# Start of a decoder block on eight cores: token blocks loaded ahead of the value tiles, and the splits, squares and products of the start put in another order

### What does this kernel compute?

```python
def rms_norm(x, g):
    xf = x.astype(jnp.float32)
    y = xf * lax.rsqrt(jnp.mean(xf * xf, axis=-1, keepdims=True) + EPS)
    return (y * g.astype(jnp.float32)).astype(x.dtype)

def hybrid_mixer(h, w_in, b_gate, b_forget, ...):        # h = rms_norm(x, mix_norm)
    z = jnp.einsum("btd,de->bte", h, w_in)
    (a_b, a_c, a_u, q, k, v, f_logit, c_val, c_gate, g_a, g_b, g_c) = split_columns(z)
    ...
    log_f = jax.nn.log_sigmoid(f_logit.astype(jnp.float32) + b_forget.astype(jnp.float32))
    o = forgetting_attention(q, k, v, log_f)
    ...
    return jnp.einsum("btd,de->bte", merged, w_o)

# x + hybrid_mixer(rms_norm(x)), then memory cross-attention, SwiGLU FFN and a last rms_norm
# x is 1024 tokens x 1024, float32; 16 heads of 64; FFN width 2816
```

### Which lines change?

The load queue takes x0, x1, tile 0, x2, tile 1, x3 to x7, and tile 2 only then (before, tile 2 stood between x3 and x4). The low parts of tiles 2 and 3 go from POOL to DVE. The high part of tile 0 is made by DVE, and the copy of the broadcast gain row by ACT. ACT's loop is written out: the squares of blocks 3 and 4 stand ahead of the high parts of blocks 2 and 3, and the splits of tiles 1 and 2 (`splits.before(T_F + 1 - AHEAD)`, with `AHEAD` 5 and the count begun at tile 1) stand ahead of the square of block 3. On PE two transposes stand ahead of each product of the forget tile.

```diff
--- before.py
+++ after.py
@@ -159,7 +159,7 @@
 
 def by_pool(n):
 
-    return n <= T_V[0] + 1
+    return n <= T_F
 
 
 POOL_TILES = [0]
@@ -577,7 +577,7 @@
             tiles = 0
             for b in range(TB):
                 sp.dma_start(xin[:, b, :], x[b * P:(b + 1) * P, :]).then_inc(x_loaded[b], 16)
-                if 1 <= b <= 3:
+                if 1 <= b <= 2:
                     load_tile(sp, tiles)
                     tiles += 1
             for n in range(tiles, T_USES):
@@ -615,7 +615,6 @@
 
             pool.wait_ge(n_ready, TB)
 
-            pool.wait_ge(w_lo_p, POOL_TILES[T_V[0] + 2])
             pool.memset(kb[:, :].bitcast(F32), 0.0).then_inc(rows_set, 1)
             pool.memset(qb[:, :].bitcast(F32), 0.0).then_inc(rows_set, 1)
             pool.wait_ge(rows_set, 2)
@@ -677,7 +676,7 @@
             for i, o in enumerate(halves(psum[0])):
                 last = pe.matmul(o, ones[0:1, :], u_flat[0:1, i * HALF:(i + 1) * HALF], start=True, stop=True)
             last.then_inc(gain_ps, 1)
-            keep_warm(5)
+            keep_warm(3)
             pe.wait_ge(const_done, 6)
 
             def norm_transpose(b):
@@ -845,18 +844,19 @@
             keep_warm(2)
             norm_transpose(1)
             keep_warm(5)
+            pe.wait_ge(gain_done, 1)
             first_keys(0)
             norm_transpose(2)
+            norm_transpose(3)
             first_forget_logits(0)
-            norm_transpose(3)
             norm_transpose(4)
             first_keys(1)
             norm_transpose(5)
+            norm_transpose(6)
             first_forget_logits(1)
-            norm_transpose(6)
-            first_forget_logits(2)
             norm_transpose(7)
             first_keys(2)
+            first_forget_logits(2)
             first_forget_logits(3).then_inc(f_done, 1)
             first_keys(3).then_inc(gemm_done, 2)
             values(0)
@@ -1105,20 +1105,31 @@
                 act.wait_ge(n_trans, b + 1)
                 rounded(act, window(b, HI), by_block(psum[2 + b % 2]), n_hi)
 
-            for b in range(TB + 1):
-                if b == 2:
-                    block_hi(b - 1)
-                for n in range(b + (b > 3), min(b + 1 + (b >= 3), TB)):
-                    act.wait_ge(x_loaded[n], 16)
-                    norm_square(act, n, xin[:, n, :], prob[:, 1, :])
-                if b == 1:
-                    splits.before(T_K[0] - AHEAD)
-                if b and b != 2:
-                    block_hi(b - 1)
-                if 2 <= b <= 3:
-                    splits.before(b - 1 - AHEAD)
-                if b == 4:
-                    act.dma_start(par[:, :], params).then_inc(par_in, 16)
+            def block_square(b):
+                act.wait_ge(x_loaded[b], 16)
+                norm_square(act, b, xin[:, b, :], prob[:, 1, :])
+
+            block_square(0)
+            block_square(1)
+            block_hi(0)
+            block_hi(1)
+            act.activation(prob[:, 0, :], psum[0][:, :], ACT.Copy).then_inc(gain_done, 1)
+            block_square(2)
+            act.wait_ge(w_hi_done, T_K[0] + 1)
+            splits.i = T_F
+            splits.before(T_F + 1 - AHEAD)
+            block_square(3)
+            block_square(4)
+            block_hi(2)
+            block_hi(3)
+            block_square(5)
+            block_hi(4)
+            block_square(6)
+            act.dma_start(par[:, :], params).then_inc(par_in, 16)
+            block_square(7)
+            block_hi(5)
+            block_hi(6)
+            block_hi(7)
             splits.before(0)
             act.wait_ge(const_done, 6)
             rounded(act, ident_r[:, :], ident[:, :], const_r)
@@ -1417,21 +1428,34 @@
                 v.wait_ge(n_hi, b + 1)
                 remainder(v, window(b, LO), by_block(psum[2 + b % 2]), window(b, HI), n_lo)
 
-            for b in range(TB + 1):
+            def block_scale(b):
+                if b >= 2:
+                    v.wait_ge(n_trans, b - 1)
+                if b == 0:
+                    v.wait_ge(gain_ps, 1)
                 if b == 2:
-                    block_lo(b - 1)
-                if b < TB:
-                    if b >= 2:
-                        v.wait_ge(n_trans, b - 1)
-                    if b == 0:
-                        v.wait_ge(gain_ps, 1)
-                    if b == 2:
-                        v.wait_ge(gain_done, 1)
-                    norm_scale(v, b, xn[:, b % 2, :], xin[:, b, :], prob[:, 0, :] if b >= 2 else psum[0][:, :])
-                    if b == 1:
-                        v.tensor_copy(prob[:, 0, :], psum[0][:, :]).then_inc(gain_done, 1)
-                if b and b != 2:
-                    block_lo(b - 1)
+                    v.wait_ge(gain_done, 1)
+                norm_scale(v, b, xn[:, b % 2, :], xin[:, b, :], prob[:, 0, :] if b >= 2 else psum[0][:, :])
+
+            block_scale(0)
+            block_scale(1)
+            v.wait_ge(w_loaded[raw_slot(T_K[0])], 16)
+            v.tensor_copy(weights(T_K[0])[HI], raw(T_K[0])).then_inc(w_hi_done, 1)
+            block_lo(0)
+            block_lo(1)
+            block_scale(2)
+            block_scale(3)
+            block_scale(4)
+            block_lo(2)
+            block_lo(3)
+            block_scale(5)
+            block_lo(4)
+            block_scale(6)
+            block_scale(7)
+            block_lo(5)
+            block_lo(6)
+            block_lo(7)
+
             def even_lo(g, half):
                 v.wait_ge(v_hi, 3 * g + half + 1)
                 b = slice(4 * half, 4 * half + 4)
```

### What does the profiler show before the change?

One profiled execution on the slowest core, in us unless ns is written; L12 is line 12 of the kernel. 1 busy time (PEld: TensorE's weight loads), 2 busy tenths in 40 slices (PEclk: granted clock), 3 DMA queues, 4 the chain that ended last, 5 costly groups with the idle time before them and its releaser, 6 DMA issues.

```text
span 597.6 us, 9317 instructions; the slowest of 8 cores (595.0 to 597.6 us)
## 1 busy us (share of the span) xinstructions
PE 579.9 (97%) x3640; PEld 508.9 (85%) x3640; DVE 499.0 (83%) x780; ACT 344.2 (58%) x445; POOL 36.1 (6%) x62
## 2 busy tenths in 40 slices
PE   8699999999999999999999999999999999999995
PEld 5699898998998998989989898888658987888884
DVE  4667789896996896887878999899957869999994
ACT  5658363543433543335435446968657578877873
POOL 2323100010010010100100010000000000000000
PEclk9899999999999999999999999999999999999999
DMA  8903743933722823515626669999999969999940
GB/s 242 323 12 106 222 143 104 254 102 101 220 70 73 242 76 104 144 42 172 179 65 180 182 219 295 296 315 337 334 305 311 343 207 311 336 342 313 342 143 36
DMA packets 34575, 121.65 MB, mean 204 GB/s; under 512 B 4753, under 2 KB 4913, under 8 KB 34514
## 3 DMA queue, kind: packets, MB, share of 16 engines
q1 hardware_dynamic: 32256, 116.93, 62.4%
q0 software_dynamic: 2128, 3.96, 2.4%
q10 hardware_dynamic: 146, 0.16, 0.1%
HBM read 120.36 MB, written 0.66 MB: 202 GB/s over the span
## 4 chain that ended last, share of the span: by engine, by line
PE 88%; DVE 5%; DMA 3%; ACT 2%; issue 1%; SPq 1%; DVEq 0%; ACTq 0%
PE ps L455 26%; PE ps L712 19%; PE ps L422 16%; PE ps L439 8%; PE ps L514 5%; PE ps L436 4%; PE ps L838 4%; DMA xin<-x 3%; PE ps L819 2%; DVE w_lo L400 2%; PE ps L973 2%; PE ps L731 1%; PE ps L821 1%; PE ps L872 1%; DVE xn L510 1%
## 5 line engine op out<-in xcount | busy, mean ns | idle before, releaser
L400 DVE TENSOR_TENSOR w_lo<-w_raw,w_hi 128x1024 fp32r<-128x1024 f32 x114 | 137.3, 1231 | 13.3 <-ACT w_hi L393 13.0
L393 ACT ACTIVATE w_hi<-w_raw 128x1024 fp32r<-128x1024 f32 x118 | 120.8, 1052 | 23.6 <-PE ps L439 16.4
L712 PE MATMUL ps<-w_hi,h_b 128*128 128x256 f32 x384 | 69.8, 282 | 0.0
L439 PE MATMUL ps<-h_b,w_hi 128*128 128x260 f32 (+1 forms) x256 | 62.2, 320 | 0.0
L712 PEld LDWEIGHTS ps<-w_hi,h_b 128*128 128x128 f32 x384 | 59.5, 189 | 0.0
L455 PE MATMUL ps<-w_hi,n_t 128*128 128x512 f32 x176 | 57.7, 399 | 0.0
L712 PE MATMUL ps<-w_lo,h_b 128*128 128x256 f32 x192 | 53.9, 281 | 0.0
L712 PE MATMUL ps<-w_hi,h_a 128*128 128x256 f32 x256 | 46.4, 282 | 0.4 <-DVE u_acc L1451 0.4
L422 PE MATMUL ps<-h_a,w_hi 128*128 128x512 f32 (+1 forms) x144 | 43.2, 386 | 1.3 <-DVE h_a L524 1.3
L436 PE MATMUL ps<-h_b,w_lo 128*128 128x130 f32 (+1 forms) x256 | 43.8, 252 | 0.0
L436 PEld LDWEIGHTS ps<-h_b,w_lo 128*128 128x128 f32 x256 | 41.5, 189 | 0.3
(11 more groups left out here) (257 smaller groups left out, 1282.3 us busy)
## 6 DMA issues: line engine op xcount, KB each, us to landing
w_raw<-wt SPq DMA_DIRECT2D x121, 512.0 KB, 6.3
raw_mid<-wt SPq DMA_DIRECT2D x36, 512.0 KB, 10.3
raw_more<-wt SPq DMA_DIRECT2D x28, 512.0 KB, 12.2
raw_early<-wt SPq DMA_DIRECT2D x13, 512.0 KB, 8.0
xin<-x SPq DMA_DIRECT2D x8, 512.0 KB, 13.3
raw_late<-wt SPq DMA_DIRECT2D x7, 512.0 KB, 9.5
raw_last<-wt SPq DMA_DIRECT2D x6, 512.0 KB, 9.6
row<-rows POOLq DMA_DIRECT2D x3, 512.0 KB, 10.1
```

The lines of the kernel that those rows point to most:

```text
L393: act.activation(hi, source, ACT.Copy).then_inc(w_hi_done, 1)
L400: eng.tensor_tensor(lo, source, hi.bitcast(F32), ALU.subtract).then_inc(w_lo_p if by_pool(n) else w_lo_v, 1)
L439: last = pe.matmul(both, w[HI][:, block], moving(kd), start=(kd == 0), stop=(kd == KD - 1))
L712: last = pe.matmul(o, x(kd)[a], both_tiles(n, b, kd), start=(kd == 0 and a == b), stop=(kd == KD - 1 and a == LO))
```

### How long did it take before?

| | us |
|---|---|
| time, median of 3 (lowest to highest) | 599.94 (598.68 to 600.48) |
| profiled execution: its own time | 599.43 |
| its span on the slowest core (all cores) | 597.6 (595.0 to 597.6) |
| PE busy in the span | 579.9 (97%) |
| DVE / ACT / POOL busy | 499.0 / 344.2 / 36.1 |

### Faster or slower?

Change in run time: +0.62%.

| | us |
|---|---|
| changed kernel, median (lowest to highest) | 603.0 (602.08 to 604.66) |
| the kernel before, timed beside it | 600.21 |
| ratio after to before, 95% interval | 1.0062 (1.0042 to 1.0082) |
| span of the profiled execution, slowest core | 600.5 (before 597.6) |

The change makes the kernel slower by 0.62%, some 3.7 us. Now and then an execution falls into a slower state, and such runs count in the medians and in no ratio: three of the eight of the kernel before (614 to 615 us), one in each later series of it, and three of the ten with tile 2 loaded early. PE is busy for as long as before (579.6 us against 579.9); what grew is its idle time, and that at the start.

The account below looks back on a forecast made before the run. PE, busy 97% of the span, was taken as the bound, so any loss at the start is kept: its end moves from 47.1 to 51.1 us, plus 4.0 less a little, giving 603.6 us, range 601.0 to 605.6.

Parts of the forecast that it names:

- The cause and the direction: At the start, ACT stands at value tile 2 before squaring block 3; PE idles some 8 us; slower, chance 0.77.
- The landing: Load of value tile 2, now the eleventh transfer: issued at 6.3 us, landed at 23.5 us with the longest landing 17.2.
- The steps between: From tile 2's landing to PE getting block 3: split about 1.05, square 1.05 plus root some 0.35, scaling 1.3 us.
- The sum: Start's end: block 3 at about 27.5 us, then 20.5, 1.0 and 2.1 us of PE work; near 51.1 us.
- The small sum: Taken off the start's plus 4.0 us: a little comes back because DVE no longer shares its work with POOL.
- The slow clock: PE's clock falls after the start's gap, with a like loss before and after; 2.3 us saved if it stays up.
- The work moved from GpSimd to VectorE: At the end of the start, the two more low parts on DVE fit beside the last products; no size given.
- The way to the other side: If tile 2 lands four us earlier, near 19.5 us: short gap, clock stays up, time near 597.5 us; faster, chance 0.1.

### Why was the prediction right, and where its steps were off?

The main cause of the slowdown: ScalarE works in its program's order, and the change makes it split value tile 2 before it squares token block 3, while the same change moves that tile's load from the seventh to the eleventh transfer. ScalarE stands 6.2 us for the load (5.5 to 6.5 us on the eight cores), block 3's square, scaling and transposes wait behind it, and TensorE idles 7.74 us. With the split of tile 2 alone moved to the end of the loop, and all else as changed, the kernel took 593.69 us against 598.79 us before (ratio 0.9919, where the change has 1.0062). So that one place is worth 1.4%, more than the whole loss. Between those two kernels the first value product comes at 50.33 and 41.31 us: of the 9.0 us, 6.4 are block 3 reaching TensorE later (26.73 against 20.34 us), and 2.6 are the same work done partly at the low clock (23.6 us from there to the first value product, against 21.0).

- The cause and the direction. The prediction read off the counting of `Splits.before` that tile 2 comes along with tile 1, and forecast the stand of ScalarE. The chain of waits of the changed kernel runs through just that: load of the weight tile until 22.65 us, its split, block 3's square, root and scaling, and TensorE at 26.73 us.
- The landing. The prediction put tile 2 at 23.5 us, from the issue of x7, the eleventh transfer before, plus the longest landing. It came at 22.7 us, 0.8 us sooner, and TensorE had block 3 at 26.7 us, where 27.5 was forecast. The steps between (split 1.06, square and root 1.4, scaling 1.3) were as the rows of the trace before had them.
- The sum. The start was forecast to end at 51.1 us, and ended at 50.33 us against 47.12 us before: 3.2 us instead of 4.0 us, and the difference is the landing. From block 3's transposes to the first value product the forecast had 23.6 us, and 23.6 us were measured. The small sum that it took off because VectorE no longer shares its work with GpSimd does not show there: that sharing had lengthened a scaling which ended before 26.54 us, where the sum began. The forecast time of 603.6 us against 603.0 us measured (ratio 1.0062, interval 1.0042 to 1.0082) is met.
- The slow clock. It was forecast to cost about the same in both kernels. So it did on the slowest cores. Before, the fifth block's transposes and the key product behind them took 6.2 us, and 3.8 us where the clock held: 2.4 us lost, against 2.6 us after. There block 3's transposes took 1.97 us and the forget product 3.76 us, where they took 1.03 and 2.12. With 30 dummy products in the gap, six of the eight cores had 0.9 to 1.8 us of gap left and kept the full clock; one of them ran both steps in 2.8 us instead of 5.2 us. The kernel still took 602.98 us, since on the slowest core the gap was 2.3 us and the clock fell there all the same. That the clock's share can be had back from the kernel's time is not shown.
- The work moved from GpSimd to VectorE. The prediction said that the two more low parts fit beside the last products. They do: the four take 4.62 us from 43.38 us on, and VectorE then still waits 0.77 us for the forget logits, whose sum ends at 49.99 us, ahead of TensorE's first value product at 50.33 us. What the move can gain lies elsewhere, and in the changed kernel it is hidden behind the longer wait. Before, the scaling of block 4 took 3.09 us on the chain, while GpSimd subtracted from 23.05 to 25.40 us; no scaling after takes more than 1.29 us. The Trainium skill, "SBUF — State Buffer", section "Who interferes with whom", says that a VectorE instruction with two inputs in SBUF contends with a GpSimd instruction that reads SBUF; this scaling reads the block and the gain row from there, and by that rule the 1.8 us are the shared port. The trace agrees: on each of the eight cores the scaling ended 1.08 or 1.09 us after the subtraction, and where the load order alone was changed, so that the subtraction came after it, the scaling took 1.28 or 1.29 us on all eight. What the move alone is worth to the kernel's time was not measured.
- The way to the other side. The prediction gave 597.5 us if tile 2 landed four us earlier. With its load put back ahead of x4 it landed at 18.4 us on the slowest core, 4.3 us earlier than in the changed kernel, and the kernel took 596.41 us (ratio 0.9952; 597.5 us would be 0.996). The step behind that time, a short gap and a clock that stays up, held on six of the eight cores, with gaps of 1.5 to 1.7 us, and these started the value products at 40.9 to 42.2 us, far earlier than such a time needs. On the slowest core the gap was still 3.61 us, the clock fell, and the start ended at 46.13 us. That the time came so near is in part luck: it lies between executions of 594.7 to 595.0 us, with no core above 593.2 us, and of 596.1 to 598.1 us, each with a core at 594.3 us or more.
- What the prediction didn't see is how much the rest of the change gains once nothing stands at tile 2: 0.8% against the kernel before. The start then ends at 41.31 us. Block 3 is squared at 16.86 us without a wait and no gap of TensorE's is longer than 0.9 us from there on. Of the 5.8 us against the kernel before, 3.4 are block 4 reaching TensorE sooner (23.14 against 26.54 us) and 2.4 are the clock that no longer falls. Which of the other edits brings how much was not measured.

That the load order was the fault by itself is not so. With the forget tile alone split early, tile 2 loaded early gave 593.8 us and loaded late 593.69 us, no difference beyond the intervals (ratios 0.9921 and 0.9919). On the kernel before, the late load alone made 600.68 us (ratio 1.0041), because there too ScalarE comes to tile 2 before it is in, and waits 4.17 us. The loss is the product of the two: a late load and an engine that meets it in the middle of a chain.

The Trainium skill, "TensorE: Matmul & The Clock Gate", section "Architectural detail: the array is 16× 32×32, not 1× 128×128", calls the queues of ScalarE and VectorE strictly first in, first out. The trace agrees: x3, loaded ahead of tile 2, was squared only at 23.64 us, after the split of tile 2, where it was squared at 16.86 us with that split out of the way.

### What carries over to other kernels?

When loads are put in a new order, go through each engine's program and ask at which instruction it first meets a load that now comes later, and what stands behind that instruction; a split that nobody needs for 25 us can hold up the chain if it stands in front of it. Take the moment at which an engine arrives from the new order, not from the old trace: a wait that the change removes brings the engine to the next wait earlier. A change of several parts that loses may hold a gain larger than the loss, and one run with the suspected place alone put right shows it.

### What did the runs show of the hardware?

- Right after 6.86 us of dummy products, gaps of TensorE of 2.27 and 2.29 us were followed by forget products of 3.25 and 3.65 us on two cores; after gaps of 0.93 to 1.83 us on the other six it took 2.12 us. With tile 2 loaded early, 2.22 us of gap gave 3.56 us, and 1.46 to 1.66 us gave 2.12 us. On the kernel before, gaps of 2.82 to 2.96 us on three cores still left the transposes right behind them at 1.09 to 1.13 us, and 3.44 us or more on the other five gave 1.97 us. I had expected the filled gap to hold the clock on every core.
- A VectorE scaling of two SBUF inputs that began while GpSimd subtracted took 3.09 or 3.10 us and ended 1.08 or 1.09 us after the subtraction, on all eight cores; apart from it, it took 1.28 or 1.29 us.
- One call of a float32 128x128x128 product shows as two matmul records of 0.11 us each (64 calls: 128 records, 14.46 us).
- The wait for the same load differs from core to core by 1 us in one execution (5.5 to 6.5 us). The slowest core of that execution waited 6.2 us, so the longest wait alone does not name it. With tile 2 loaded early six cores did not wait at all, and the metric was set by the core that waited 2.04 us.
